# Constant multiplies on TensorE inside known waits of a two-block transformer kernel

## What was changed

TensorE gets a helper `fill(n)`: it takes the next bank and multiplies the constant tile of ones n times with 256 columns of constants, in fp32, each time into the same 256 columns of that bank. Nobody reads them. It is called at eleven places, with 113 multiplies in all (the entry of `FILL` counts once, at step 7 of the windowed attention); at fences it stands behind the drain's signal and ahead of the waits.

```diff
+FILL = {"swa": {7: 5}, "nsa": {}}
...
+    fill_at = itertools.count()
+
+    def fill(n, among=tuple(range(8))):
+
+        b = take(("fill", next(fill_at)), among=among)
+        for _ in range(n):
+            pe.matmul(b[:, 0:256], ones, m.cst[:, 0:256], start=True, stop=True)
+
-    def fence(i):
+    def fence(i, filled=0):
         pe.drain().then_inc(*up("fence_pe", i))
+        if filled:
+            fill(filled)
         pe.wait_ge(*at("fence_act", i))
         pe.wait_ge(*at("fence_dve", i))
         pe.wait_ge(*at("fence_pool", i))
...
             j = i - 7
+            if i in FILL[kind]:
+                fill(FILL[kind][i], ON_PT)
             if 0 <= j < nu:
                 b = take((kind, "pt", j), (kind + "_act", "pt", j), among=ON_PT)
                 pe.wait_ge(*at(kind + "_pool", "scaled", j))
...
     run(attention("swa", swa_pairs, 1, m.swa_P, m.swa_T, (0, 1, 2), (3, 4), (5, 6)), gdn_front())
-    fence(1)
+    fence(1, 14)
...
         if t:
             first_X(t - 1)
+    fill(6)
     first_X(3)
     for lv in range(5):
...
         ins.then_inc(*up("gdn_pe", "o", c))
+    fill(11)
     for f in range(4):
         b = take(("gdn", "yT", f), (("gdn_act", "gdn_dve")[f % 2], "yT", f))
...
-    fence(9)
+    fence(9, 7)
 
     gemm("w_out0")
     gemm("w_out1")
...
         if c:
             gemm(name, ("ln2", "mid"))
         else:
+            fill(10)
             first_gemm(name, "ln2", m.xs1, False)
...
+    fill(14)
     first_gemm(W2[0], "n1", m.x, True)
...
     run(attention("nsa", nsa_pairs, 2, m.nsa_P, m.nsa_T, (0, 1, 2), (3, 4), (5, 6), compressed), ssm())
-    fence(16)
+    fence(16, 6)
     row_of("g1", m.diag1)
...
     row_of("g2", m.diag2)
+    fill(11)
     b = take(("route", "pos"), ("route", "cnt"))
     pe.wait_ge(*at("route", "mks"))
...
     pe.matmul(b[:, 128:160], ones, m.mks[:, 3, 0:32], start=False, stop=True).then_inc(*up("route_pe", "pos"))
+    fill(17)
     b = take(("route", "tok"), ("route", "tb"))
...
     wd_ = m.gud.rearrange("p (a k n) -> p a k n", a=2, k=4)
+    fill(12)
     tokens("xT", m.gx[0], "gx0", 0)
     tokens("xTd", m.gxd, "gxd", 0)
```

More of the change, by code:

```diff
@@ L1 @@
+import itertools
 import math
```

## The program it belongs to

```python
def reference(x, ...):
    x = first_block(x, ...)
    return second_block(x, c_2, ...)

def first_block(x, ...):
    h = rmsnorm(x, ln1[l])
    proj = h @ w_in[l]
    y_a = gated_deltanet(qkv_a, z_a, b_a, a_a, ...)
    y_b = dilated_attention(heads_b(q_b), heads_b(k_b), heads_b(v_b), slopes)
    x = x + jnp.concatenate([y_a, y_b], axis=-1) @ w_out[l]
    h = rmsnorm(x, ln2[l])
    gate = causal_dwconv(h @ w_gate[l], ffn_conv[l])
    x = x + (jax.nn.silu(gate) * (h @ w_up[l])) @ w_down[l]
    return rmsnorm(x, ln_f)

def second_block(x, c, ...):
    h = rms_norm(x, norm1_g[l]) * (1.0 + sc1) + sh1
    x = x + g1 * token_mixer(h, ...)
    h = rms_norm(x, norm2_g[l]) * (1.0 + sc2) + sh2
    x = x + g2 * hier_moe(h, ...)
    return rms_norm(x, final_g)
```

## Where the time went without the edit

| | |
|---|---|
| median of 3 runs | 1796.89 us |
| profiled execution, its own time | 1796.5 us |
| profiled execution, span | 1795.2 us |
| mean granted TensorE clock | 0.959 of 2.4 GHz |
| TensorE busy | 1650.0 us, 92% |
| VectorE busy | 938.2 us, 52% |
| ScalarE busy | 699.9 us, 39% |
| GpSimd busy | 357.4 us, 20% |
| TensorE's share of the chain that ended last | 85% |

### Its profile

The page is one execution under the profiler, slowest core; times in us unless marked ns, Lnnn a source line. Parts: engine busy times, 40 slices in busy tenths (PEclk is TensorE's granted clock), DMA queues, the critical chain, the costliest instruction groups (busy, mean ns, idle before and its releaser), DMA issues.

```text
span 1795.2 us, 23753 instructions
## 1 busy us (share of the span) xinstructions
PE 1650.0 (92%) x8980; PEld 1202.1 (67%) x8980; DVE 938.2 (52%) x1869; ACT 699.9 (39%) x1518; POOL 357.4 (20%) x353
## 2 busy tenths in 40 slices
PE   6999879978999999998999599999999959999992
PEld 5887559966888888877888366667888743334330
DVE  4742674445677666665434866653344762323224
ACT  4432752245333334464322577774334531112111
POOL 0000635001222220000000255550010122333330
PEclk9999899989999999999999699999999979999996
DMA  6221000042344443341310000006114349999964
GB/s 277 107 94 47 1 1 1 1 188 78 143 178 177 181 182 141 129 188 48 141 47 24 0 8 8 8 8 258 68 74 187 139 164 352 400 372 394 383 250 158
DMA packets 40224, 251.66 MB, mean 140 GB/s; under 512 B 17904, under 2 KB 18032, under 8 KB 23600
## 3 DMA queue, kind: packets, MB, share of 16 engines
q1 hardware_dynamic: 23120, 223.49, 31.9%
q10 hardware_dynamic: 3168, 15.07, 2.2%
q0 software_dynamic: 13824, 11.58, 2.0%
HBM read 293.99 MB, written 18.87 MB: 174 GB/s over the span
## 4 chain that ended last, share of the span: by engine, by line
PE 85%; DVE 7%; DMA 3%; ACT 3%; issue 1%; SPq 0%; POOL 0%; DVEq 0%; ACTq 0%; POOLq 0%
PE banks L2214 17%; PE banks L2216 16%; PE banks L2215 16%; PE banks L2667 8%; PE banks L2152 7%; PE banks L2683 4%; PE banks L2275 3%; PE banks L2297 2%; DMA plain<-in_moe_gu,arena 2%; PE banks L2452 1%; PE banks L2458 1%; PE banks L2546 1%; PE banks L2463 1%; DVE units L1204 1%; ACT arena L623 1%
## 5 line engine op out<-in xcount | busy, mean ns | idle before, releaser
L623 ACT ACTIVATE units<-arena 128x512 fp32r<-128x512 f32 (+2 forms) x416 | 250.8, 626 | 475.8 <-PE banks L2216 471.2
L1204 DVE TENSOR_TENSOR units<-arena,units 128x512 fp32r<-128x512 f32 x370 | 252.2, 705 | 281.3 <-ACT units L623 281.0
L2214 PE MATMUL banks<-hx,units 128*128 128x512 f32 x800 | 314.8, 393 | 3.5 <-DVE arena L1655 1.7
L2216 PE MATMUL banks<-hx,units 128*128 128x512 f32 x800 | 312.0, 390 | 0.0
L2215 PE MATMUL banks<-hx,units 128*128 128x512 f32 x800 | 311.8, 390 | 0.0
L2214 PEld LDWEIGHTS banks<-hx,units 128*128 128x128 f32 x800 | 150.7, 188 | 35.5 <-issue 4.8
L2216 PEld LDWEIGHTS banks<-hx,units 128*128 128x128 f32 x800 | 150.5, 188 | 31.6
L2215 PEld LDWEIGHTS banks<-hx,units 128*128 128x128 f32 x800 | 150.8, 189 | 30.6
L2152 PE MATMUL banks<-arena 128*128 128x128 f32 (+2 forms) x768 | 120.2, 291 | 48.9 <-ACT arena L623 13.8
L623 ACT ACTIVATE arena<-banks 128x512 f32<-128x512 f32 (+3 forms) x194 | 107.3, 568 | 143.9 <-PE banks L2152 72.9
L2214 PE MATMUL banks<-units 128*128 128x512 f32 x380 | 151.0, 397 | 8.4 <-DVE units L1204 8.4
(11 more groups left out here) (422 smaller groups left out, 2529.8 us busy)
## 6 DMA issues: line engine op xcount, KB each, us to landing
arena<-in_moe_gu SPq DMA_DIRECT2D x32, 2048.0 KB, 13.8
arena<-in_w_in SPq DMA_DIRECT2D x17, 2048.0 KB, 9.4
arena<-in_moe_dn SPq DMA_DIRECT2D x32, 1024.0 KB, 9.9
arena<-in_ada SPq DMA_DIRECT2D x12, 2048.0 KB, 10.7
arena<-in_w_gu SPq DMA_DIRECT2D x11, 2048.0 KB
arena<-in_w_out SPq DMA_DIRECT2D x4, 2048.0 KB, 7.7
arena<-in_w_down SPq DMA_DIRECT2D x4, 2048.0 KB, 9.8
arena<-in_cmp_w SPq DMA_DIRECT2D x2, 2048.0 KB
```

What stands on the lines that cost most here:

```text
L623: return func(dst, src, ACT.Copy, scale=scale)
L1204: tt(lo, src, hi.bitcast(F32), SUB).then_inc(*up("gemm_dve", "lo", c.part, u))
L2214: pe.matmul(bs[i], sh[:, q], mh, start=c.first and k == 0, stop=False)
L2216: return pe.matmul(bs[i], sl[:, q], mh, start=False, stop=c.last and k == c.kn - 1)
```

## On the chip

The kernel now needs 0.50% less time.

| | before | after |
|---|---|---|
| median of 10 runs | 1798.72 us | 1790.36 us |
| lowest to highest | 1794.04 to 1809.65 us | 1786.62 to 1792.53 us |
| profiled execution, span | 1795.2 us | 1789.5 us |
| mean granted TensorE clock | 0.959 | 0.976 |

The ratio is 0.9950, 95% interval 0.9936 to 0.9964: 8.4 us less by the medians. The forecast was 1783 us, 13.9 us less.

The account below looks back on a forecast made before the run. The prediction took TensorE, busy for 92% of the span, to bound the kernel. Three quarters of the half-clock saving in seven stretches (36.66 us, 18.3 us at 2.4 GHz), 14 us, and nothing for the windowed attention gave 1783 us, range 1776 to 1791.

Parts of the forecast that it names:

- The clock holds while constants are multiplied: At the filled waits: 113 fp32 multiplies of 256 columns keep 2.4 GHz, sparing the half-speed work behind them.
- One fill takes 0.43 us and the large ones sit inside their waits: One 256-column multiply takes 0.43 us; 17 take 7.3 us in a 7.69 us wait; fence 16's six overrun about 1 us.
- Three quarters of 18.3 us, what half speed cost in seven waits, reach the end, 14 us: Seven half-clock stretches hold 36.66 us, 18.3 us at 2.4 GHz; three quarters of the saving, 14 us, reaches the end.
- Routing passes on three quarters of its 4.5 us: Routing's 9.07 us at half clock falls under the overall three quarters let through, though a part hides behind VectorE and DMA.
- The five multiplies at the start of the windowed attention cost nothing: Five fills enter a 1 us wait at half clock, ahead of 3.77 us of half-clock work; nothing counted, gain or cost.
- the sum: The forecast's total: 14 us gained from seven half-clock stretches, nothing for the windowed attention, ending at 1783 us.
- The strongest way to the other side, the clock not holding and 1820 us: Filling doesn't hold the clock, multiplies take twice as long, kernel ends near 1820 us; slower by over 0.2% had chance 0.06.

## Afterwards

### Why the prediction was right in its mechanism and too large in its size

The main cause of the measured gain is that TensorE's clock stays at 2.4 GHz through the filled waits, so most of the real work behind them isn't done at half speed. With the same bank order but no multiplies the kernel took 1797.96 us beside 1798.07 (ratio 1.000, 0.9981 to 1.0018), and the clock stood at 0.50 behind the waits. With all the multiplies and the bank order of before it took 1788.41 us beside 1798.69 (ratio 0.9957, 0.9940 to 0.9974). The change itself took 1790.36 us beside 1798.72 (ratio 0.9950, 0.9936 to 0.9964).

- **The clock holds while constants are multiplied: right, but for fence 16.** Around fence 1, fence 9, ln2 (the normed product of the first block's feed-forward part), n1 (that of the second block's mixer) and fence 16 the granted clock reads 1.00 from the wait to the work behind it, where it had read 0.50 behind each. The Trainium skill, "TensorE: Matmul & The Clock Gate", section "What's actually happening", puts it so: "the default state is throttled, and activity releases the throttle." The two traces agree with that order, with 1.00 behind filled waits and 0.50 behind the same waits unfilled. Fence 16 is no proof of it: with the bank order of before and all multiplies the clock fell to 0.55 behind it, after 1.29 us more of waiting, and in a kernel with only routing filled it read 1.00 behind the unfilled wait of 2.36 us.
- **One fill takes 0.43 us and the large ones sit inside their waits: right.** The 17 ahead of the token sums took 7.58 us in a wait of 7.69 us, and 0.56 us of waiting was left, as their reader's data still came by VectorE. The six behind fence 16 pushed g1's row by 1.8 us, not 1, and hid behind the 4.73 us transfer of glu.
- **Three quarters of 18.3 us, what half speed cost in seven waits, reach the end, 14 us: the failed term.** It was 8.4 us by the medians, just under half, though in the trace of the change the clock was at 2.4 GHz in all these places but for 4 us behind routing's last fill. The places are not alike. Compared multiply by multiply with the trace of the kernel before, yT and w_out0, on the two sides of fence 9, gave most of what full speed can save, which is half of the half-speed work: 3.62 us of 4.5. The work of w_out0 is a row of TensorE's own products without a wait between them. At fence 1 it was 1.15 us of 2.0: VectorE's twelve products, the last six at 1.09 us each beside GpSimd's, ended 1.63 us later after a start 1.78 us later, and only the wait behind them got shorter. At ln2 and n1, where the first product waits for VectorE's split of the tiles, it was 0.68 us of 1.55 and 0.23 us of 1.4. But the kernel before had a quick trace there: of five other traces with n1 unfilled one took the same time and four took 1.90 to 2.29 us more, so the fill of n1 is worth more than this pair shows. The 2.61 us behind fence 16 can't be put down to its fill, as the kernel with only routing filled won 2.63 us there too.
- **Routing passes on three quarters of its 4.5 us: wrong, at most 1.6 us.** Filled alone, routing took 1798.08 us beside 1798.07 (ratio 1.0003, 0.9991 to 1.0015), so no gain was measured and 3.4 us are excluded. The token sums went from 3.62 to 1.96 us, but VectorE ended its parallel work only 0.23 us ahead of their reader, so that is all there was to win at that wait. Behind it two waits for gathers, 1.90 and 1.46 us, outlast the last fill, and the clock fell to 0.57 in the 4 us of work that follow. The expert stage then waits for gathered weights.
- **The five multiplies at the start of the windowed attention cost nothing: wrong by about a microsecond in the traces.** The forecast put them into a wait of 1 us; the idle time there was 0.47 us. They took 3.62 us at half clock, and the earlier return to 2.4 GHz paid only part; the attention took 1.42 us longer in the trace of the change, and 0.96 and 1.27 us longer in two other traces with these five. In the times this is not separated from zero: alone they gave 1.0012 (0.9998 to 1.0026), and with all others in place and the bank order of before the kernel took 1789.45 us without them (ratio 0.9950, 0.9930 to 0.9969) and 1788.41 us with them.
- **What the sum left out: stages that nobody filled.** In the compressed stage the profiled run of the change lost 1.4 us, as the clock was at half for longer there than before. With the bank order kept, the trace shows the clock held at that place, and 1.5 us won instead. None of these kernels fills anything there, and ten traces differ by up to 4 us between n1 and fence 16, so this comes and goes without a fill. The spans of two profiles (5.7 us) and the medians (8.4 us) differ mainly because the profiled execution of the kernel before, at 1796.5 us, was 2.2 us quicker than its median, while that of the change was 0.4 us slower.
- **The strongest way to the other side, the clock not holding and 1820 us, did not come.** Another risk of the change was not foreseen: `fill` takes a bank and moves the turn. In the change itself this costs a wait of 0.83 us at n1, which VectorE hides. With only the last first_X, yT, fence 9, ln2 and fence 16 filled, the turn put the third transposed tile of ln2 into the bank of the second, TensorE waited 3.50 us, and the kernel took 1800.24 us; with the old turn it took 1794.08 us (ratios 1.0013, 1.0001 to 1.0026, and 0.9975, 0.9963 to 0.9986).

What stays open: the four parts measured alone (the five places just named, with the old turn, -0.25%; routing +0.03%; the windowed attention +0.12%; fence 1 with n1 -0.15%, interval -0.28 to -0.02%) sum to -0.25%. The whole gave -0.50%, and -0.43% with the bank order kept. The difference is within the uncertainty of the sum, and no run says whether the places help each other. What decides whether the clock falls behind fence 16 stays open too.

### What to carry to other kernels

Multiplies on constants in a known wait buy back the half-speed work behind it, and only that: price a fill by the busy time of TensorE at 0.50 behind the wait, halve it, and then ask whether TensorE or the reader of its results sets the pace there. Read that busy time from several traces: at n1 unfilled, the same work took up to 2.3 us more in one trace than in another. Fill waits that are longer than the fill at 2.4 GHz, leave short ones at half clock alone (the windowed attention lost 1.0 to 1.4 us by its fill), and look for a second wait behind the filled one.

Let the filler write without taking a turn in a rotation that real work shares. A change in who gets which buffer can cost more than the filler earns: five fills gave a ratio of 1.0013 with the turn moved and 0.9975 with it kept.

### What the runs showed of the hardware

VectorE's products of 128x512 fp32 behind fence 1 took 0.62 us each while GpSimd was idle and 1.09 us each while GpSimd did the same kind of product; no run was made to tell that from other causes.

Behind an unfilled wait, both the clock's fall and its return differ between traces that do the same work in the same place. Behind the unfilled wait at n1 the half speed ended at 815.1 us in the kernel before, while in the kernel with the banks' turn alone all of 812 to 821 us read 0.50. Behind fence 16, unfilled, the clock read 0.50 after a wait of 2.38 us in one trace and 1.00 after a wait of 2.36 us in another. The compressed stage, never filled, read 1.00 in one trace and 0.71 in another. Single traces therefore differ by up to 2.3 us at n1 and 2.9 us behind fence 16, and a comparison needs several of them, stage by stage, or the medians. Filled, the stages from fence 1 to n1 took the same time to 0.1 us in all four or five traces that had them filled, but for the one in which ln2's tiles shared a bank.
